# Gate blocks of the own tokens moved into the DeltaNet rounds of a hybrid decoder step

**Trace summary.** How to read it: one execution, slowest core, us unless ns; L and a number is a source line. 1 busy time by engine, 2 the same in 40 slices (tenths; PEclk the granted TensorE clock), 3 DMA queues, 4 the chain that set the end, 5 groups by cost and what they waited for, 6 DMA issues and landing times.

```text
span 503.2 us, 8774 instructions; the slowest of 8 cores (495.2 to 503.2 us)
## 1 busy us (share of the span) xinstructions
PE 469.5 (93%) x3692; PEld 445.3 (88%) x3692; DVE 213.0 (42%) x475; ACT 153.5 (30%) x344; POOL 60.1 (12%) x60
## 2 busy tenths in 40 slices
PE   0899999999999999999999788997999999999996
PEld 0679999999989989999898777981899999999996
DVE  1796876665653079384401365671432000000003
ACT  1965644544654522021020351450321000000001
POOL 4000200000001881112016001130000000000000
PEclk9999999999999999999999887698999999999999
DMA  8703833111593831100626872776089999999001
GB/s 218 249 1 131 288 85 85 48 36 42 141 301 105 180 114 35 49 2 1 155 56 169 204 237 64 232 219 222 1 262 317 344 326 323 331 337 363 13 2 42
DMA packets 57193, 79.66 MB, mean 158 GB/s; under 512 B 15922, under 2 KB 41666, under 8 KB 56770
## 3 DMA queue, kind: packets, MB, share of 16 engines
q1 hardware_dynamic: 55618, 74.89, 47.9%
q0 software_dynamic: 1536, 4.21, 3.1%
HBM read 70.13 MB, written 8.97 MB: 157 GB/s over the span
## 4 chain that ended last, share of the span: by engine, by line
PE 85%; DMA 6%; DVE 3%; issue 3%; ACT 2%; POOL 0%; SPq 0%; DVEq 0%; POOLq 0%; ACTq 0%
PE PS L1736 11%; PE PS L1741 11%; PE PS L1579 11%; PE PS L1580 11%; PE PS L1584 11%; PE PS L1532 3%; PE PS L1681 2%; DMA lt_d<-lt_t 2%; PE PS L1571 2%; DMA x_all<-xT 2%; PE PS L1434 2%; PE PS L1513 2%; PE PS L1666 2%; PE PS L1541 1%; PE PS L1463 1%
## 5 line engine op out<-in xcount | busy, mean ns | idle before, releaser
L1579 PE MATMUL PS<-act_hi,hi_a 128*128 128x342 f32 x360 | 116.7, 328 | 1.8 <-issue 1.8
L1580 PE MATMUL PS<-act_lo,hi_a 128*128 128x342 f32 x360 | 114.4, 322 | 1.6 <-issue 1.6
L1580 PEld LDWEIGHTS PS<-act_lo,hi_a 128*128 128x128 f32 x360 | 68.5, 190 | 3.7 <-issue 3.5
L1579 PEld LDWEIGHTS PS<-act_hi,hi_a 128*128 128x128 f32 x360 | 68.5, 190 | 0.8 <-issue 0.6
L1584 PE MATMUL PS<-act_hi,lo_a 128*128 128x342 f32 x360 | 64.7, 322 | 0.0
L1736 PE MATMUL PS<-a_t,raw_c 128*128 128x130 f32 x512 | 59.1, 275 | 0.0
L1584 PEld LDWEIGHTS PS<-act_hi,lo_a 128*128 128x128 f32 x360 | 58.9, 191 | 0.0
L1741 PE MATMUL PS<-u_t,raw_c 128*128 128x130 f32 x512 | 58.8, 275 | 0.0
L1736 PEld LDWEIGHTS PS<-a_t,raw_c 128*128 128x128 f32 x512 | 58.2, 190 | 0.0
L1741 PEld LDWEIGHTS PS<-u_t,raw_c 128*128 128x128 f32 x512 | 58.0, 191 | 0.0
L1378 DVE SCALAR_TENSOR_TENSOR z_t<-PS,rs_t 128x390 f32<-128x390 f32 (+1 forms) x11 | 6.1, 552 | 100.8 <-PE PS L1736 93.8
(11 more groups left out here) (313 smaller groups left out, 687.7 us busy)
## 6 DMA issues: line engine op xcount, KB each, us to landing
raw_c<-wup SPq DMA_DIRECT2D x32, 512.0 KB, 18.7
raw_c<-wdn SPq DMA_DIRECT2D x32, 512.0 KB, 18.7
raw_a<-win SPq DMA_DIRECT2D x19, 512.0 KB, 5.1
x_all<-xT SPq DMA_DIRECT2D x3, 1368.0 KB, 15.5
wo_t<-wo SPq DMA_DIRECT2D x8, 512.0 KB
ahead_b<-win SPq DMA_DIRECT2D x6, 512.0 KB, 9.4
kn_d<-nat SPq DMA_DIRECT2D x4, 512.0 KB, 3.6
bv_d<-nat SPq DMA_DIRECT2D x4, 512.0 KB, 5.5
```

The costliest lines, as they stand in the source:

```text
L1579: pe.matmul(out, hi[:, k, :], act_hi[:, g, k], start=(k == 0), stop=False)
L1580: pe.matmul(out, hi[:, k, :], act_lo[:, g, k], start=False, stop=False)
```

**Old kernel.**

- time, median of 3 runs: 505.62 us (505.49 to 508.34)
- profiled execution: 504.97 us, span of its slowest core 503.2 us
- TensorE busy: 469.5 us, 93%
- VectorE, ScalarE busy: 213.0 us, 153.5 us
- chain that ended last: TensorE 85%, DMA 6%, VectorE 3%, issue 3%
- granted TensorE clock, page slices 22 to 29 (276.8 to 377.4 us): 0.8 0.8 0.7 0.6 0.9 0.8 0.9 0.9, in all others 0.9 or more
- VectorE multiply by column and row, 128x342 (L1009): 570 ns

**Task.**

```python
h = rmsnorm(x, ln1)
qa, ka, va, fa, qkv_b, z, bb, aa = split_cols(h @ w_in)
...                                  # attention -> fo, DeltaNet -> go
gz = z.reshape(B, L, H_B, DV_B).astype(jnp.float32)
go = rmsnorm(go, w_gnorm) * jax.nn.silu(gz)
mix = jnp.concatenate([fo.reshape(B, L, MIX_A), go.reshape(B, L, MIX_B)], axis=-1)
h = x + mix @ w_o
u = jax.nn.relu(rmsnorm(h, ln2) @ w_up)
return h + (u * u) @ w_down
```

**Patch.** Blocks 17 to 20 leave the sequence of blocks. Instead x of the own tokens is loaded from memory again (`x_z`), scaled on VectorE in round stage (0,1) with the norm's weight and factors, and four tasks `z` in the rounds make the gates with weights loaded into the places that `wo` takes later; ScalarE applies SiLU to each straight from PSUM. The loads of `wo` come later and in another order, and the transposed values of head 3 (`vn`), the last triangles and some tasks of the sample are placed elsewhere. In stage (s, t), s is the round and t the stage.

```diff
--- before.py
+++ after.py
@@ -71,7 +71,7 @@
     (2, 1): ("gates", 0), (3, 0): ("kn", 0), (3, 1): ("prefix", 0), (4, 0): ("kn", 1), (5, 0): ("kn", 2), (6, 0): ("kn", 3),
     (7, 0): ("rows", 0), (7, 1): ("spread", 0), (7, 2): ("vn", 0),
     (8, 1): ("vn", 1), (8, 2): ("tri", 0), (9, 0): ("vn", 2), (10, 0): ("tri", 1), (12, 0): ("tri", 2), (13, 0): ("tri", 3),
-    (14, 0): ("tri", 4), (15, 0): ("tri", 5), (16, 0): ("tri", 6), (17, 0): ("tri", 7), (19, 0): ("vn", 3), (21, 1): ("qsum", 0),
+    (14, 0): ("vn", 3), (15, 0): ("tri", 4), (16, 0): ("tri", 5), (21, 0): ("tri", 6), (21, 1): ("tri", 7), (21, 2): ("qsum", 0),
     (22, 0): ("qk", 0), (22, 2): ("pt", 0), (23, 0): ("av", 0), (23, 2): ("pv", 0),
     (24, 0): ("qk", 1), (24, 2): ("pt", 1), (25, 0): ("av", 1), (25, 2): ("pv", 1),
     (26, 0): ("qk", 2), (26, 2): ("pt", 2), (27, 0): ("av", 2), (27, 2): ("pv", 2), (28, 0): ("qk", 3), (28, 2): ("pt", 3),
@@ -79,13 +79,14 @@
 
 AUX_G = {
     (0, 0): ("av", 3), (0, 2): ("pv", 3), (0, 4): ("ot", 0), (0, 5): ("qb", 0), (0, 6): ("dec7", 0),
-    (1, 0): ("bias", 0), (1, 2): ("pred", 0), (1, 4): ("outer", 0), (1, 5): ("qk7", 0), (1, 6): ("so", 0),
-    (2, 5): ("mxt", 0), (2, 7): ("mall", 0), (3, 1): ("psum", 0), (3, 5): ("spv", 0), (3, 7): ("spc", 0), (4, 1): ("pt7", 0),
+    (1, 0): ("bias", 0), (1, 1): ("z", 0), (1, 2): ("pred", 0), (1, 3): ("z", 1), (1, 4): ("outer", 0), (1, 6): ("z", 2), (1, 7): ("so", 0),
+    (2, 1): ("qk7", 0), (2, 3): ("z", 3), (2, 5): ("mxt", 0), (2, 7): ("mall", 0),
+    (3, 1): ("psum", 0), (3, 7): ("spv", 0), (4, 1): ("spc", 0), (4, 2): ("pt7", 0),
 }
 SCORES = [(0, 5), (0, 6), (0, 7), (1, 1), (1, 3), (1, 5), (1, 7), (2, 1)]
 AUX_AT = {t: i for i, t in enumerate(list(AUX.values()) + list(AUX_G.values()))}
 
-IN_45 = {("tri", i): k for k, i in enumerate((0, 1, 3, 5, 7))}
+IN_45 = {("tri", i): k for k, i in enumerate((0, 1, 3, 5))}
 IN_67 = {t: k for k, t in enumerate(t for t in AUX_AT if t not in IN_45)}
 NAT_AT = {t: i for i, t in enumerate(t for t in AUX_AT if t[0] in ("kn", "vn", "av"))}
 
@@ -95,8 +96,15 @@
     return CQ0 <= n < KV0
 
 
+def gated(n):
+
+    return Z0 <= n < KV0
+
+
 def groups(n):
 
+    if gated(n):
+        return []
     if not own(n):
         return [(g * G3, G3) for g in range(3)]
     return [(OWN0 - 4, NO + 4)] if n < QA0 else [(OWN0, NO)]
@@ -110,7 +118,7 @@
 def bank_before(n):
 
     if n == KV0:
-        return n - 4
+        return QA0
     if not own(n):
         return n - 2
     return CQ0 - 2 if n == CQ0 else max(CQ0 - 1, n - 4)
@@ -118,8 +126,8 @@
 
 
 AHEAD = {9: 0, 10: 1, 11: 2, 12: 3, 13: 4, 14: 5}
-SPARE = {15: 0, 16: 1, 17: 2, 18: 3}
-ROUND = [n for n in range(NBLK) if n not in SPARE and n not in AHEAD]
+SPARE = {15: 2, 16: 3}
+ROUND = [n for n in range(NBLK) if n not in SPARE and n not in AHEAD and not gated(n)]
 
 
 def slot_before(n):
@@ -263,6 +271,7 @@
         sc = place("sc", [P, SEQ], at + 12352)
         pT = place("pT", [P, 2, NT, P], at + 16448)
         wo_t = [place(f"wo_t{k}", [P, D], at + 4096 * k if k < 6 else WO_TAIL + 4096 * (k - 6)) for k in range(KT)]
+        x_z = place("x_z", [P, KT, NO], at + 16384)
         at += 24640
         QT_AT = at
         qT, cq, zs, kO, vO = (place(s, [P, H, NO], at + 2080 * i) for i, s in enumerate(("qT", "cq", "zs", "kO", "vO")))
@@ -327,6 +336,8 @@
         first_split, w_hi_done, w_lo_done, pool_copied = sem("first_split"), sem("w_hi_done"), sem("w_lo_done"), sem("pool_copied")
         group_done, evacuated = sem("group_done"), sem("evacuated")
         dve_step, act_step, pool_step = sem("dve_step"), sem("act_step"), sem("pool_step")
+        xz_ready, z_in = sem("xz_ready"), sem("z_in")
+        xz_in = sem("xz_in")
         conv_done, silu_done, qk_sq = sem("conv_done"), sem("silu_done"), sem("qk_sq")
         gate_abs, gate_log, gate_logs, expal_ready = (sem(s) for s in ("gate_abs", "gate_log", "gate_logs", "expal_ready"))
         spread_ready, gexp_ready = sem("spread_ready"), sem("gexp_ready")
@@ -445,7 +456,7 @@
         def wait_used(eng, n):
 
             if n >= 2:
-                before = max(m for m in (n - 2, *SPARE) if m < n and ((SPARE[m] < 2) == (n % 2 == 1) if m in SPARE else not own(m)))
+                before = max((m for m in (n - 2, *SPARE) if m < n and ((SPARE[m] < 2) == (n % 2 == 1) if m in SPARE else not own(m))), default=CQ0 - 2)
                 blocks_made(eng, before)
 
         def low_part(eng, n):
@@ -499,8 +510,8 @@
             sp.dma_start(conv_o[0:2, :], conv_in).then_inc(out_done, 16)
             asked = 3
             for n in range(NBLK):
-                while asked < NBLK and (asked in AHEAD or slot_before(asked) <= n):
-                    if asked not in AHEAD:
+                while asked < NBLK and (asked in AHEAD or gated(asked) or slot_before(asked) <= n):
+                    if asked not in AHEAD and not gated(asked):
                         load_weight(asked, win[asked])
                     asked += 1
                 if n == 3:
@@ -516,7 +527,7 @@
                         send_rows(sp, name, i)
                     if name == "tri":
                         send_triangles(sp, i)
-                if n == 20:
+                if n == KV0:
 
                     for i in range(2):
                         sp.wait_ge(lt_out[i], 16 * NT // 2)
@@ -563,6 +574,11 @@
                 load_chunk(c)
             sp.dma_start(SS[:, :, :], ssm_in).then_inc(state_in, 16)
             sp.wait_ge(kv_copied, 2 * H)
+            sp.wait_ge(aux_made, made(("pt", H - 1)))
+            sp.dma_start(x_z[:, :, :], xT[2][:, :, own_cols(NO)]).then_inc(xz_in, 16)
+            sp.wait_ge(aux_made, made(("av", H - 1)))
+            for i in range(H):
+                sp.dma_start(wo_t[i].rearrange("p (k c) -> p k c", c=P), win[Z0 + i]).then_inc(z_in, 16)
             sp.dma_start(kT_o, kO[:, :, :]).then_inc(out_done, 16)
             sp.dma_start(vT_o, vO[:, :, :]).then_inc(out_done, 16)
             sp.wait_ge(gate_logs, 1)
@@ -586,17 +602,19 @@
                 for k in range(k0, k1):
                     sp.dma_start(wo_t[k][:, :], wo[k]).then_inc(wo_in, 16)
 
-            load_wo(0, 3)
             load_chunk(4)
             for t in range(6, NT):
                 load_triangles(t)
             load_chunk(5)
-            load_wo(3, 6)
+            sp.wait_ge(aux_taken, taken(("z", 1)))
+            load_wo(0, 2)
+            sp.wait_ge(aux_taken, taken(("outer", 0)))
+            sp.dma_start(sssm_o, SS[:, :, :]).then_inc(out_done, 16)
             load_chunk(6)
             load_chunk(7)
             load_wo(6, KT)
-            sp.wait_ge(aux_taken, taken(("outer", 0)))
-            sp.dma_start(sssm_o, SS[:, :, :]).then_inc(out_done, 16)
+            sp.wait_ge(aux_taken, taken(("z", 3)))
+            load_wo(2, 6)
 
             sp.wait_ge(aux_taken, taken(("so", 0)))
             sp.wait_ge(qg_ready, 1)
@@ -792,7 +810,7 @@
             def aux(name, i):
                 if name in ("spread", "tri", "qsum", "qk", "dec7", "mall") or (name, i) == ("kn", H - 1):
                     functions(LN_EXP)
-                if name in ("dec7", "qk7", "pt7", "qb", "rows", "spread", "tri", "qsum", "kn", "vn", "av", "qk", "pt", "ot"):
+                if name in ("dec7", "qk7", "pt7", "qb", "rows", "spread", "tri", "qsum", "kn", "vn", "av", "qk", "pt", "ot", "z"):
                     act.wait_ge(aux_made, made((name, i)))
                 if name == "rows":
                     act.wait_ge(zeroed, 6)
@@ -855,6 +873,9 @@
                     act.activation(QG[:, :, :], heads(7), ACT.Exp).then_inc(aux_taken, 1)
                 if name == "pt7":
                     act.activation(QKT[:, :, :], heads(7), ACT.Copy, scale=-1.0).then_inc(aux_taken, 1)
+                if name == "z":
+                    functions(SILU)
+                    act.activation(zs[:, i, :], PS[:, 7, 0:NO], ACT.Silu).then_inc(aux_taken, 1)
                 if name == "qb":
                     act.activation(qb[:, :], PS[:, 7, :], ACT.Copy).then_inc(aux_taken, 1)
                 if name == "mall":
@@ -894,12 +915,8 @@
                         act.activation(sqq[:, 0:H * NO].rearrange("p (h c) -> p h c", h=H), cq[:, :, :], ACT.Square)
                         act.activation(sqq[:, H * NO:].rearrange("p (h c) -> p h c", h=H), ckT[:, :, SEQ:TOK], ACT.Square)\
                            .then_inc(qk_sq, 1)
-                    if n == KV0 - 3:
+                    if n == 15:
                         high_part(KV0)
-                    if n == KV0 and g == 0:
-                        functions(SILU)
-                        blocks_freed(act, KV0 - 1)
-                        act.activation(zs[:, :, :], zs[:, :, :], ACT.Silu).then_inc(silu_done, 1)
                     if (n, g) in AUX and not early:
                         aux(*AUX[n, g])
 
@@ -1059,8 +1076,6 @@
                         ins = dve.tensor_tensor(cb[:, m % 2, 3 + a:3 + a + w], src, f, ALU.mult)
                     elif n < Z0:
```

(33 more changed lines are left out.)

**After the run.** Slower: a run takes 1.6% more time than it did.

| | before | after |
|---|---|---|
| time, median of 10 runs each, same chip | 505.18 us | 513.63 us |
| ratio to the kernel before, 95% interval | | 1.0161 [1.0131, 1.019] |
| profiled execution | 504.97 us | 512.82 us |
| span of its slowest core | 503.2 us | 511.1 us |

The kernel became 8.45 us slower, between the forecast of 507.5 us and the upper end of its range, 514 us, of which 0.4 us were left. Slower by over 1% had been given a chance of 0.32, less than the 0.42 for a time within 1%. This is the page after; the line of slices has 12.78 us in each digit.

What follows compares the result with a forecast made beforehand. TensorE was taken to bound both places the change touches. The terms -7.2 +1 +9.5 -2.5 -2.5 +5 were written as +3 us, less about 1 us for overlapping waits: 507.5 us, range 499 to 514.

Steps and rivals of the forecast that it cites:

- Gain ahead of the key/value blocks: Before the key/value blocks: removing four gate blocks gives back 7.2 us, less 1 us of new wait at block 21.
- The stall at x: Step (0,1): VectorE stops for reloaded x ahead of the last attention head's work, free at 296 to 299 us; costs about 5 us.
- The rounds: Rounds: gate products add 9.5 us; filled idle time and a shorter value-page wait take off 2.5 us each.
- The overlap of 1 us: Over the whole sum: about 1 us taken off for waits that overlap.
- The rival: x lands within 4 us, VectorE hardly stops, denser rounds keep full clock: 499 us; faster by over 1% had chance 0.26.

**Why the prediction was right about the side and short on the size.**

The prediction forecast 507.5 us, 2 us more than the old kernel, and 513.63 us was measured, 0.4 us inside its range. The side and the mechanism of the loss were right. That the time still fell into the range was in part luck: its largest new cost was forecast at about half of what it measured. Its terms add up to +3.3 us, written as +3.

**The main cause.** The changed kernel is 8.45 us slower (505.18 to 513.63 us) because VectorE, which works in order, stands for 11 us in the first round at the load of x, and the small division of the last attention head, which TensorE waits for, stands behind it. TensorE sat idle for 7.4 to 10.9 us there, by core, and the stretch from the end of the blocks to the transposes behind that division grew by 9.35 us. The stall put into the old kernel, with no gate product moved, cost 1.9% (ratio 1.0191, interval 1.0138 to 1.0245). With the wait for x moved six stages later and all else kept, the kernel took 519.74 us where the changed one took 525.91 us on the same chip, at 1.0043 of the old kernel (interval 0.9996 to 1.0091).

**Gain ahead of the key/value blocks: forecast 7.2 us less 1 us, measured 4.85 us.** Leaving out four own blocks did not give back all of their time. Three things filled part of it: the transposes of head 3's values, moved up, wait 1.9 us for a SiLU, a triangle waits 0.6 us for their copy, and on two cores the next task waits 0.8 and 1.0 us for a triangle. With seven eighths of those products left out of the old kernel and nothing moved, the stretch shrank by 3.05 us of 6.3 us: about half of them was covered by other engines' work anyhow. The step sized the give-back too high, by 1.35 us. On the chip of the later runs the give-back was 3.1 to 4.0 us (148.0 us with the old blocks, 144.9 and 144.0 us with the new), so this term is known to about 1 us only.

**The stall at x: forecast about 5 us, measured 9.35 us. This is the step that failed.** The mechanism was right: VectorE stops in stage (0,1), ahead of the last head's work. Its parts were about right too: load 10.0 us forecast and 8.5 us measured, scaling 2 us and 2.2 us. What was wrong is how they were put together, in two places. The forecast's own figures, a request at 287.5 us, 10.0 us and 2 us, give 299.5 us, which is 8 us behind the transposes at 291.56 us. It wrote 296 to 299 us, which is 4.4 to 7.4 us behind them, and took 5 us, near the lower end. The other part is the request: the forecast put it 2.6 us behind the end of the blocks, which on that core was at 284.9 us. Measured on the slowest core it stood 4.5 us behind it (285.3 and 280.8 us), since the queue that asks for it first issues other loads. Request, load, scaling and division, 4.5 + 8.5 + 2.2 + 0.5 us, make up the 15.7 us from the end of the blocks to the transposes on that core; the median core of the old kernel took 6.65 us. SyncE on the slowest core, start us, us, what:

```profile
280.27 0.36 SPq L555 DMA_DIRECT2D kn_g<-kn_d  x1
280.68 0.58 SPq L556 DMA_DIRECT2D bv_g<-bv_d  x1
281.30 1.02 SPq L555 DMA_DIRECT2D kn_g<-kn_d  x1
282.37 1.71 SPq L556 DMA_DIRECT2D bv_g<-bv_d  x1
284.12 1.09 SPq L575 DMA_DIRECT2D SS<-ssm_in  x1
285.30 0.63 SPq L578 DMA_DIRECT2D x_z<-xT  x1
```

Five requests took from 280.27 to 285.21 us. The Trainium skill ("DMA: Bandwidth & Descriptors", section "Issuing engines are not separate DMA queues") calls the time of issuing usually small relative to the transfer. One by one the trace agrees in part: an issue took 0.36 to 1.71 us, and the loads of the chunks landed after 4.7 to 5.5 us (medians). Five in a row, though, stood 4.9 us before a load of 8.5 us. With x asked for ahead of those five and of the wait for the copied keys and values, TensorE's wait fell to between 1.5 and 6.3 us and the ratio from 1.0161 to 1.0069.

**The rounds: forecast +9.5 us of products, -2.5 us and -2.5 us of idle time filled, so +4.5 us; measured +4.25 us** from the transposes to the MLP. The products did take 9.8 us, one of the four at half clock, 3.84 us. The sum agreed; the split is less sure than that looks. In this stretch TensorE's busy time rose by 7.05 us (79.4 to 86.45 us, medians over the cores) and its waits fell by 3.65 us (8.65 to 5.0 us), where 5 us had been forecast: the wait of up to 2.5 us behind the outer product went, and a gate block now waits 1.3 us for the sample's state instead. Neither ScalarE's SiLU (0.4 us of waiting) nor a lower clock (0.81 to 0.90 by core before, 0.84 to 0.89 after) accounts for it. With the stall moved away, seven eighths of the products were worth 2.65 us on the path and not 6.3, and the rest of the 4.25 us has no experiment of its own.

**The overlap of 1 us** that was taken off was not there, as far as the parts tell: -4.85 + 9.35 + 4.25 us is 8.75 us, and 8.45 us was measured.

**The rival, that x lands within 4 us and the time ends at 499 us,** did not happen: it took 8.5 us. Nor did denser rounds keep the clock up: right after the stall, from 296.5 to 312 us, the granted clock was 0.50.

Not tried: gate weights that land early enough for the late scaling. Their place in SBUF holds data of attention until its last transposes, so this takes another layout. It stays open whether the change would then gain over the kernel before.

**What to carry to other kernels.**

Before work is put into an idle stretch of an engine, look at what stands behind it in that engine's queue: if the new instruction waits for a load, everything behind it waits too, and an idle engine becomes the critical one. Cost such a wait as request plus landing plus work, counted from the event that lets the request go, against the first thing behind it, with all shifts of the same change included. And time taken out of a busy stretch comes back only as far as no other engine's work covered it: here 4.85 us of 7.2 us.

**What the runs showed that was not expected.**

- The issue of one load by the SyncE queue took 0.36 to 1.71 us (the DMA engines' share was 1.01 from 282 to 287 us), so the order of requests moved x by 5 us (request at 278.8 us in the changed kernel, 273.8 us with x asked first, on the first core, with blocks that ended at 273.7 and 273.5 us).
- A second wait sat behind the first: with the stall gone, the gate weights, 2 MB in four loads (9.3 us each to land in the changed kernel, median), held TensorE for 1.9 to 7.2 us at the first gate block.
- The same stall had different after-effects: in the old kernel with the stall added, the mean granted clock of the rounds was 0.73 to 0.82 by core, in the changed kernel on the same chip 0.82 to 0.89. Why is open.
- Chips differ by more than the change: the MLP's products took 116.2 us on the chip of the first runs and 125.05 to 126.45 us on another, with the same instructions, at granted clocks of 0.8 to 0.9 in single slices. Only ratios on one chip carry over.
